# Slot silu one block later, a reordered start of the state steps, epsilon on VectorE, and two FFN units issued inside the chunk loop

**Trace summary.** How to read it: one execution, slowest core, us unless ns; L and a number is a source line. 1 busy time by engine, 2 the same in 40 slices (tenths; PEclk the granted TensorE clock), 3 DMA queues, 4 the chain that set the end, 5 groups by cost and what they waited for, 6 DMA issues and landing times.

```text
span 1266.5 us, 21009 instructions; the slowest of 8 cores (1258.1 to 1266.5 us)
## 1 busy us (share of the span) xinstructions
PE 1053.2 (83%) x6470; PEld 532.9 (42%) x6470; DVE 826.8 (65%) x1882; ACT 618.4 (49%) x1181; POOL 650.9 (51%) x601
## 2 busy tenths in 40 slices
PE   1668999999988988963347777699999999999995
PEld 0134455464543443432234454344444444444442
DVE  2024565656588778786758886377777777845655
ACT  0036665545444444534658999666566566510000
POOL 3058438043037767573734776555555555435554
PEclk9888998989999999995558999799999999999998
DMA  9948965130015043252213774144464455232322
GB/s 189 235 141 251 215 206 200 68 104 31 2 34 180 30 158 104 80 163 103 67 64 105 182 204 149 67 58 51 52 72 52 51 64 62 47 120 100 134 100 84
DMA packets 110318, 138.63 MB, mean 109 GB/s; under 512 B 55296, under 2 KB 62720, under 8 KB 110208
## 3 DMA queue, kind: packets, MB, share of 16 engines
q1 hardware_dynamic: 52688, 113.56, 27.4%
q0 software_dynamic: 55504, 23.06, 15.7%
q10 hardware_dynamic: 2016, 0.67, 0.3%
HBM read 137.24 MB, written 23.07 MB: 127 GB/s over the span
## 4 chain that ended last, share of the span: by engine, by line
PE 58%; DVE 14%; ACT 10%; issue 10%; DMA 4%; POOL 2%; DVEq 0%; POOLq 0%; ACTq 0%; another core or an unknown queue 0%; SPq 0%
PE pball L833 23%; PE pball L851 11%; PE pball L580 6%; PE pball L589 5%; PE pball L642 4%; DMA s_arena<-w_ada 3%; ACT s_arena L1070 3%; PE pball L521 2%; DVE s_arena L1327 2%; DVE s_arena L1325 2%; ACT s_arena L1052 1%; ACT s_arena L1032 1%; PE pball L649 1%; POOL s_arena L1623 1%; DVE s_sty L1314 1%
## 5 line engine op out<-in xcount | busy, mean ns | idle before, releaser
L833 PE MATMUL pball<-s_arena 128*128 128x512 bf16 x1344 | 293.1, 382 | 2.0 <-ACT s_arena L1070 2.0
L833 PEld LDWEIGHTS pball<-s_arena 128*128 128x128 bf16 x1344 | 132.1, 98 | 162.8 <-issue 6.1
L1560 POOL TENSOR_SCALAR s_arena<-s_arena,s_mod 128x512 bf16<-128x512 f32 (+1 forms) x144 | 110.8, 788 | 162.0 <-PE pball L589 62.7
L851 PE MATMUL pball<-s_arena 128*128 128x512 bf16 x672 | 145.4, 379 | 0.9 <-DMA s_arena<-w_down 0.9
L1108 ACT ACTIVATE s_xt<-pball,s_fcb,s_fcw 128x512 f32<-128x512 f32 x112 | 87.1, 778 | 82.6 <-PE pball L833 82.6
L1670 POOL TENSOR_TENSOR s_arena<-s_xt 128x512 bf16<-128x512 f32 x56 | 71.2, 1272 | 98.9 <-ACT s_xt L1099 98.9
L1501 DVE SCALAR_TENSOR_TENSOR s_xt<-pball,s_fcw,s_xt 128x504 f32<-128x504 f32 x112 | 82.7, 739 | 57.7 <-ACT s_xt L1108 57.4
L642 PE MATMUL pball<-s_arena 128*128 128x512 bf16 x512 | 116.4, 379 | 3.5 <-ACT s_xt L952 3.0
L580 PE MATMUL pball<-s_arena 128*128 128x512 bf16 (+1 forms) x448 | 110.5, 395 | 1.2 <-DVE s_arena L1208 1.2
L589 PE MATMUL pball<-s_arena 128*128 128x512 bf16 x416 | 103.7, 394 | 0.0
L1204 DVE SCALAR_TENSOR_TENSOR s_arena<-pball,s_cwk,s_arena 128x511 f32<-128x511 f32 (+1 forms) x56 | 39.9, 712 | 93.8 <-ACT s_arena L915 93.0
(11 more groups left out here) (208 smaller groups left out, 2083.7 us busy)
## 6 DMA issues: line engine op xcount, KB each, us to landing
s_arena<-xoT SPq DMA_DIRECT2D x12, 2048.0 KB, 10.2
s_arena<-w_ada SPq DMA_DIRECT2D x64, 256.0 KB, 3.7
s_arena<-w_up POOLq DMA_DIRECT2D x42, 256.0 KB, 4.8
s_arena<-w_ada SPq DMA_DIRECT2D x4, 2048.0 KB, 40.1
s_arena<-xT SPq DMA_DIRECT2D x4, 2048.0 KB, 8.6
s_xt<-x SPq DMA_DIRECT2D x16, 512.0 KB, 4.5
x1s<-s_arena SPq DMA_DIRECT2D x16, 512.0 KB, 2.7
s_arena<-x1s SPq DMA_DIRECT2D x16, 512.0 KB, 3.7
```

Source lines behind the costliest of these rows:

```text
L833: mm = pe.matmul(PB[2 * (u % 4) + w], lhsT=w_up[fc % NWU][:, w, k, :], rhs=h2T[:, k, g * 512:(g + 1) * 512], start=(k == 0), stop=(k == 7))
L851: mm = pe.matmul(PB[b + hlf], lhsT=gT[fc][:, i * 128:(i + 1) * 128], rhs=w_dn[fc][:, hlf * 512:(hlf + 1) * 512], start=(fc == 0), stop=(fc ...
L1560: ins = pool.tensor_scalar(out=hTs[sl % 2][:, k, g * W:(g + 1) * W], in0=xin[:, k, :], scalar1=mod[:, 8 + k, vec:vec + 1], scalar2=mod[:, ...
```

**Timings so far.**

| stage, us from the span's start | PE busy us (matmuls) | DVE busy us | ACT busy us | granted PE clock |
|---|---|---|---|---|
| 110 to 163, context and first slots | 48.53 (357) | 29.29 | 33.52 | 0.91 |
| 163 to 224, slots | 57.79 (505) | 34.46 | 35.56 | 0.92 |
| 224 to 285, slots | 61.00 (506) | 36.64 | 29.93 | 0.94 |
| 410 to 463, one own group | 45.92 (242) | 42.53 | 25.04 | 1.00 |
| 580 to 640, state steps | 16.30 (116) | 46.99 | 36.59 | 0.50 |
| 640 to 785, chunk loop | 102.59 (1016) | 108.65 | 121.04 | 0.90 |
| 785 to 810, end of the chunk loop | 13.99 (69) | 5.85 | 18.32 | 0.77 |
| 850 to 1120, FFN | 269.08 (1256) | 206.60 | 154.46 | 1.00 |

**Task.**

```python
hx = x * (1 + sc1) + sh1
px = einsum('bld,dn->bln', hx, w_in)
ya = gmlp_mix(px[..., :512], px[..., 512:1024], ...)     # gelu, normalize per head of 128, 128x128 mix, u * mixed
hb, o_pre, _ = mlstm_branch(px[..., 1024:], ..., ctx_state)
    # qk = silu(dwconv3(...)); gates by exp and log_sigmoid; a scan over chunks of 128 in both directions
x = layer_norm(ALPHA * x + g1 * mixer_out(ya, hb, o_pre, mix_norm_g, w_out), ln1_g, ln1_b)
a = einsum('bld,df->blf', x * (1 + sc2) + sh2, w_up)     # w_up: 1024 x 5376
val, gate = split(dwconv3(a, ...))                       # along rows of 64 tokens
x = layer_norm(ALPHA * x + g2 * einsum('blf,fd->bld', silu(gate) * val, w_down), ln2_g, ln2_b)
```

**Change tried.** Five things move. In the slots ScalarE runs the silu of a block of k after the next block's centre tap, and the gates' exponentials, the sums, the weighting, the transposes and the state matmuls shift by one block to match. The row broadcast of g1 and its diagonal rows go behind the first kv matmuls and the first state step. The epsilon that GpSimd added before its power goes to VectorE, behind the aggregate of the moments. Units 0 and 1 of the FFN's up projection are issued in turns NT+1 and NT+2 of the chunk loop on TensorE. The FFN's banks are rotated by one pair, and the last output projection goes to banks 4 and 5.

```diff
...
                 k_mm(n, h)
+                if n and h == 3:
+                    state_mm(n - 1)
                 if h < GT[n]:
                     v_mm(n, h)
-                if h == 1 and n in B_FIRST:
+                if h == 2 and n in B_FIRST:
                     slot_sums(BLOCK_OF[n])
-                if n and 2 * h < GT[n - 1]:
-                    k_T(n - 1, h)
+                if n and h in (1, 2) and 2 * h <= GT[n - 1]:
+                    k_T(n - 1, h - 1)
                 if h == 3 and n in B_LAST and n < NG - 1:
...
                     own_gates()
-                if n and h == 2:
-                    state_mm(n - 1)
         gate_sums(0, NT, 8)
...
         pe.wait_ge(s_ya, NT)
-        pe.wait_ge(s_m3, 8)
-        bcast_row(0, diag1, 6)
         pe.wait_ge(s_kto, NT)
...
         kv_mm(0)
+        pe.wait_ge(s_m3, 8)
+        bcast_row(0, diag1, 6)
         pe.wait_ge(s_bce, 1)
...
                 pe.wait_ge(s_yT, c + 1)
-                if c:
+                if c == 0:
+                    pe.wait_ge(s_wsc, 8)
+                elif c < NT - 1:
                     pe.wait_ge(s_zt, c)
                 else:
-                    pe.wait_ge(s_wsc, 8)
+                    pe.wait_ge(s_hr, NT)
             for k in range(8):
-                mm = pe.matmul(PB[hlf], lhsT=yTq[c % 2][:, k, :], rhs=w_out[:, k, hlf * 512:(hlf + 1) * 512], start=(k == 0), stop=(k == 7))
+                mm = pe.matmul(PB[hlf if c < NT - 1 else 4 + hlf], lhsT=yTq[c % 2][:, k, :], rhs=w_out[:, k, hlf * 512:(hlf + 1) * 512], start=(k == 0), stop=(k == 7))
             if hlf:
...
             mm.then_inc(s_ftr, 1)
+        def up(u):
+            fc, g = u // 4, u % 4
+            if g == 0:
+                pe.wait_ge(s_wup[fc % NWU], 32 * (fc // NWU + 1))
+            if u == 0:
+                pe.wait_ge(s_h2T, 8)
+                pe.wait_ge(s_hr, NT)
+            elif u == 1:
+                pe.wait_ge(s_h2T, 16)
+                pe.wait_ge(s_zt, NT - 1)
+            elif u == 2:
+                pe.wait_ge(s_h2T, 2 * NT)
+            elif u == 3:
+                pe.wait_ge(s_zt, NT)
+            for w in range(2):
+                if u >= 4:
+                    pe.wait_ge(s_ta, 2 * (u - 4) + w + 1)
+                for k in range(8):
+                    mm = pe.matmul(PB[2 * ((u + 3) % 4) + w], lhsT=w_up[fc % NWU][:, w, k, :], rhs=h2T[:, k, g * 512:(g + 1) * 512], start=(k == 0), stop=(k == 7))
+                mm.then_inc(s_up, 1)
...
-
-        pe.wait_ge(s_h2T, 2 * NT)
-        pe.wait_ge(s_zt, NT)
-        for fc in range(NFC):
-            pe.wait_ge(s_wup[fc % NWU], 32 * (fc // NWU + 1))
-            for g in range(4):
-                u = 4 * fc + g
-                for w in range(2):
-                    if u >= 4:
-                        pe.wait_ge(s_ta, 2 * (u - 4) + w + 1)
-                    for k in range(8):
-                        mm = pe.matmul(PB[2 * (u % 4) + w], lhsT=w_up[fc % NWU][:, w, k, :], rhs=h2T[:, k, g * 512:(g + 1) * 512], start=(k == 0), stop=(k == 7))
-                    mm.then_inc(s_up, 1)
+            if p >= NT + 1 and p < NT + 3:
+                up(p - NT - 1)
+        for u in range(2, NUNIT):
+            up(u)
...
             q = i + 1 if i else 0
-            b = 2 * (q % 4)
+            b = 2 * ((q + 3) % 4)
             pe.wait_ge(s_gT, 4 * (NFC - 1) + i // 4 + 1)
...
         pe.wait_ge(s_ta, 2 * (NUNIT - 3) + 2)
-        bcast_row(1, zq[2], 2)
+        bcast_row(1, zq[2], 0)
         for i in range(1, NT):
...
             act.wait_ge(s_kps, e + 1)
+            if e >= 3:
+                act.wait_ge(s_ksl, e - 2)
             act.activation(out=ktap[e % 3][:, 0:W], in_=PB[e % 2][:, 0:W], func=AF.Identity, bias=qkb[:, 4 + h:5 + h],
...
                     v_ev(n, h)
-                k_silu(n, h)
-                if h == 2 and n in B_FIRST:
+                if h:
+                    k_silu(n, h - 1)
+                elif n:
+                    k_silu(n - 1, 3)
+                if h == 0 and n in B_FIRST and n:
+                    slot_gates(BLOCK_OF[n])
+                if h == 3 and n in B_FIRST:
                     slot_weights(BLOCK_OF[n])
-                if h == 2 and n == NG - 1:
+                if h == 3 and n == NG - 1:
                     own_softplus()
-            if n in B_LAST and n < NG - 1:
-                slot_gates(BLOCK_OF[n] + 1)
+        k_silu(NG - 1, 3)
         own_exps()
...
-        bcast_ev(0, g1bc, 6)
         act.wait_ge(s_sz, 1)
...
             ins.then_inc(s_Sb, 1)
+            if j == 0:
+                bcast_ev(0, g1bc, 6)
...
                     act.wait_ge(s_gT, u - 2)
-                act.activation(out=tcv[w][u % 3], in_=PB[2 * (u % 4) + w], func=AF.Identity,
+                act.activation(out=tcv[w][u % 3], in_=PB[2 * ((u + 3) % 4) + w], func=AF.Identity,
                                bias=fcb[:, ch:ch + 1], scale=fcw[:, ch, 1:2]).then_inc(s_tc, 1)
...
-        bcast_ev(1, g2bc, 2)
+        bcast_ev(1, g2bc, 0)
         for i in range(NT):
...
                     dve.wait_ge(s_gin, BLOCK_OF[n] + 1)
-                if n and h == 3:
-                    state_add(n - 1)
                 k_taps(n, h)
-                if n and 2 * h < GT[n - 1]:
-                    k_weight(n - 1, h)
-                if h == 0 and n in B_FIRST:
+                if n >= 2 and h == 0:
+                    state_add(n - 2)
+                if n and h in (1, 2) and 2 * h <= GT[n - 1]:
+                    k_weight(n - 1, h - 1)
+                if h == 1 and n in B_FIRST:
                     slot_totals(BLOCK_OF[n])
-                if h == 1 and n in B_FIRST:
+                if h == 2 and n in B_FIRST:
                     slot_exponent(BLOCK_OF[n])
...
         own_chunk_sums()
+        state_add(NG - 2)
         k_weight(NG - 1, 0)
...
                 ins = dve.bn_aggr(out=mv[:, r + g, :], in_=stats[:, r + g, :])
-            ins.then_inc(s_mvg, 1)
+            V.inc(ins)
+            dve.wait_ge(V.sem, V.n)
+            dve.tensor_scalar_add(out=rstd[:, r:r + 4], in0=mv[:, r:r + 4, 1], scalar1=EPS).then_inc(s_mvg, 1)
...
                 ins = dve.bn_aggr(out=mvy[:, r + g, :], in_=sty[:, g, :])
-            ins.then_inc(s_ymv, 1)
+            V.inc(ins)
+            dve.wait_ge(V.sem, V.n)
+            dve.tensor_scalar_add(out=rsy[:, r:r + 4], in0=mvy[:, r:r + 4, 1], scalar1=EPS).then_inc(s_ymv, 1)
...
             mod3_add(2 * g)
-        mod3_add(7)
-        dve.wait_ge(s_m3, 8)
+        dve.wait_ge(s_m3, 7)
         def diag_rows(base, dg):
...
-        dve.wait_ge(s_ksl, NK0 + 32)
-        diag_rows(16, diag1)
         dve.wait_ge(s_vps, NSLT + 64)
...
                 v_weight(NT - 1 - j)
+            if j == 0:
+                dve.wait_ge(s_ksl, NK0 + 32)
+                diag_rows(16, diag1)
             state_step(j)
             if j == 0:
+                mod3_add(7)
                 V.inc(dve.tensor_scalar_add(out=mod[:, 32:40, 0], in0=mod[:, 32:40, 0], scalar1=1.0))
...
                 dve.wait_ge(s_x1st[c % 3], 16 * (c // 3))
-            dve.scalar_tensor_tensor(out=zb[c % 3], in0=xt[c % 2][:], scalar=ALPHA, in1=PBALL[:, 0:1024], op0=ALU.mult, op1=ALU.add).then_inc(s_zt, 1)
+            dve.scalar_tensor_tensor(out=zb[c % 3], in0=xt[c % 2][:], scalar=ALPHA, in1=PBALL[:, 0:1024] if c < NT - 1 else PBALL[:, 2048:3072], op0=ALU.mult, op1=ALU.add).then_inc(s_zt, 1)
...
         for u in range(NUNIT):
-            P = [PB[2 * (u % 4) + w].rearrange("p (r c) -> p r c", c=64) for w in range(2)]
+            P = [PB[2 * ((u + 3) % 4) + w].rearrange("p (r c) -> p r c", c=64) for w in range(2)]
             t = [tcv[w][u % 3].rearrange("p (r c) -> p r c", c=64) for w in range(2)]
...
         dve.wait_ge(s_up, 2 * NUNIT)
+        dve.wait_ge(s_m3, 8)
         diag_rows(40, zq[2])
...
                 dve.wait_ge(s_out[i % 3], 16 * (i // 3))
-            b = 2 * ((i + 1 if i else 0) % 4)
+            b = 2 * (((i + 1 if i else 0) + 3) % 4)
             for hlf in range(2):
...
             pool.wait_ge(s_ymv, i + 1)
-            P.inc(pool.tensor_scalar_add(out=rsy[:, r:r + 4], in0=mvy[:, r:r + 4, 1], scalar1=EPS))
-            pool.wait_ge(P.sem, P.n)
             pool.tensor_tensor(out=rsy[:, r:r + 4], in0=rsy[:, r:r + 4], in1=mhalf[:, 0:4], op=ALU.pow).then_inc(s_yrs, 1)
...
             pool.wait_ge(s_mvg, i + 1)
-            P.inc(pool.tensor_scalar_add(out=rstd[:, r:r + 4], in0=mv[:, r:r + 4, 1], scalar1=EPS))
-            pool.wait_ge(P.sem, P.n)
             pool.tensor_tensor(out=rstd[:, r:r + 4], in0=rstd[:, r:r + 4], in1=mhalf[:, 0:4], op=ALU.pow).then_inc(s_rsg, 1)
...
```

**Predicted.** No one engine was taken to bound the changed stages, PE the FFN behind them, VectorE the own segment's q/k half. 7 + 4.5 + 4 - 5 = 10.5 us saved gave 1257 us, range 1246 to 1267.

**Effect.** Change in run time: +2.5%.

The changed kernel took 1305.38 us in the median of 4 runs (1295.3 to 1320.03), against 1269.12 us (1267.67 to 1273.97). The ratio is 1.0252, 95% interval 1.0155 to 1.035: the kernel is slower, and whether by more than 2% is open. In some executions the cores of a die show a lower granted clock than the others and the time is some per cent longer; the ratios and, from here on, the medians are of the other executions, in which the changed kernel took 1298.19 us. The profiled execution took 1295.3 us.

What follows compares the result with a forecast made beforehand.

Steps and rivals of the forecast that it cites:

- The slots: Slots: PE's 9.1 us silu wait goes, new 2 to 3 us weights waits may come at one-group blocks; 4 us saved.
- the prediction's own way to the other side: Later weights hold PE 3 us at all six one-group blocks, FFN gain lost: 11 us lost, about 1279 us; slower 0.08.
- The own segment: Own segment: sixteen epsilon operations of 0.26 us in the VectorE-bound half lose 4 us, the first halves 1 more.
- The state steps: First state step starts about 6 us earlier, second still waits for the broadcast's eviction; 4.5 us saved.
- The FFN: Loop's end and up projections: two early units fill idle PE time and part of the cold start goes; 7 us saved.

**Why the prediction was wrong.**

**The main cause.** The kernel became slower because the gate weights, which follow the silu of a block's third column block on ScalarE, moved with it behind the eviction of the block's last v projection, while TensorE starts the next block's gate matmuls only when these weights are written. Behind four of the six one-group blocks TensorE finished its last v projection and then stood 3.0 to 3.3 us for that eviction, the silu, a 1.28 us table load and the weights; before, it had stood 0.6 us there at one of the four and not at all at the others. With that one call moved ahead of the fourth centre tap, and nothing else undone, the slots of core 7 went from 293.5 back to 269.4 us, its span from 1281.3 to 1254.9, and the kernel from 1298.19 us (1305.38 with every execution counted) to 1262.63, against 1268.94 for the kernel before. The slots' new order alone, in the kernel before, made it 1294.09 us.

**The slots: the step that failed.** The prediction said that the wait for silu, 9.1 us, should go, that "PE may meet a new wait of 2 to 3 us at each one-group block" in place of the 7.5 us for the weights, and then "Net I count 4 us saved". The slots lost 25.2 us instead. (It had the weights behind a block's last silu; they follow the third of four.) How often the new wait was counted is not said: at six blocks, 2 us each would leave 4.6 us saved, and 3 us each would lose 1.4. On core 7 the waits for the weights grew from 8.6 to 19.1 us. These 10.5 us more are what the prediction's own way to the other side had, 18 in place of 7.5, though it gave a slower kernel a chance of 0.08. The wait for silu did go: it was 8.1 us, 6.1 of them inside the stage. So far that is about 4 us lost. The rest the prediction put at nothing, without a reason: other waits, and the clock. Four waits of TensorE grew or were new, 14.2 us together: state matmuls for weighted k (2.3 to 7.0 us), gate sums for totals (3.1 to 6.3), the own gates' sums for softplus, whose call had moved a block later (new, 3.4), and transposes for the weighting of earlier ones (new, 2.9).

**What a wait costs beyond itself.** The prediction priced a wait at its length. Behind each of the six waits for the weights TensorE ran for a while at the lower level, 1.2 GHz: at one of these blocks, with 3.11 us of wait, the eight matmuls behind the gates took 3.30 us in place of 1.89. (A wait is not the only thing that brings it: behind the 128 narrow gate matmuls of a four-group block, with no wait before them, the next eight matmuls took 3.11 us on core 7, and 3.57 in the kernel before.) Over the slots the granted clock fell from 0.94 to 0.91, and the same 2102 matmuls were busy 7.3 us longer; with 17.9 us of idle time that is the whole 25.2 us. With the weights moved ahead, both went back (idle 20.3 us, busy 249.1, clock 0.94). The Trainium skill, page "TensorE: Matmul & The Clock Gate", section "What's actually happening", says that the default state of TensorE's clock is the throttled one and that activity releases it; the trace agrees, by the 3.30 us against 1.89 behind the gap.

**The new order without its fault.** With the weights ahead the slots took 269.4 us, against 268.3 before. So the shift of silu by itself bought nothing here: it removed a wait of 8.1 us, and those for weighted k, for softplus and in front of the transposes came in its place (idle time in the stage 20.3 us, against 19.5 before). The gain that the prediction hoped for in the slots was not there even in the best order that was run.

**The table load.** The load that stood in TensorE's way took 1.28 us in every row. The Trainium skill, page "ScalarE activation tables: per-element evaluation and per-set limits", section "What a function is on this engine", puts two functions of different sets 1283 ns apart; the trace agrees. The number of loads is the same, 47 on core 7 in the kernel before, in the changed one and in the one with the weights ahead. What changed is whether TensorE waits behind one.

**The own segment: right for the change as it stood.** The prediction had 5 us lost, since VectorE is the bound in the q/k half. The segment grew by 6.6 us; with the epsilon back on GpSimd it fell by 4.7. The slots' new order alone, without the epsilon, lengthened it by 1.9. But with the slots' order of before and the epsilon on VectorE it was 223.4 us, 8.9 more than before, so the price of the epsilon depends on what stands ahead of it. That it came out near 5 is in part luck; what makes it larger there was not found.

**The state steps: right.** 4.5 us were forecast. From the last own projection to the last kv matmul it took 69.8 us in place of 74.3, which is 4.5 less; the first step began 6.2 us sooner, where 6 were forecast. This is read from the stage's length; no run undid the part alone. The broadcast of 3.6 us went behind the first step, and the second step still waited for its eviction.

**The FFN: right in kind, and uneven in size.** 7 us were forecast, and the end of the loop with the up projections took 8.8 us less on core 7. The two units ran in 3.62 us each inside the loop, and the rest began at full speed. On the eight cores the gain was 3.5 to 8.8 us, about 5 in the middle: on core 0, with 4.8, the first 86 matmuls of the rest took 21.62 us, 0.251 each, where core 7 had 0.218. With the slots' order of before put back it was 5.1 us on core 7, 332.3 against 337.4. This part, too, was not undone alone.

**The sum.** On core 7 the five stages give 25.2 + 6.6 - 4.5 - 8.8 = 18.5 us lost, and the loop's body 0.5 less; the span grew by 22.4, of which 4.6 had gone by before the first slot matmul. The slowest core of that run, core 4, was another 12.3 us behind, with its slots at clock 0.83 (305.8 us in place of 293.5). That the whole change, at 1298.19 us, was no faster than the slots' new order alone, at 1294.09, fits this, as the profile of the latter has no such stretch; it is not shown for the executions without a profile. In the form with the weights ahead the same sum, 1.1 + 6.7 - 4.5 - 8.6, is 5.3 us saved on core 7, and 1262.63 against 1268.94 was measured.

**What to carry to other kernels.**

When a pipeline is shifted by one block, follow each value to the engine that waits for it, not only the one that motivated the shift: a small result (here 16 weights a partition) may gate the engine that bounds the stage. Count a new wait once for every time that it occurs, and add the restart at the lower clock behind it. In an in-order queue the place of a small call relative to one eviction can be worth more than the rest of the change: here about 24 us, against 13 us of gains elsewhere on core 7.

**What the runs showed of the hardware.**

Small dependent operations are cheap to look at and not to have: 32 additions on 128x4 elements, 0.17 us each, with a semaphore wait before each, made the own segment 4.7 us longer in the changed kernel, about 0.15 us a piece, and, with the slots in their order of before, 8.9 us longer, 0.28 a piece.
